# Seven half-depth products in place of eight for the value and gate tiles of a first FFN

**Trace summary.** One profiled execution on the slowest core, in us unless ns is written; L12 is line 12 of the kernel. 1 busy time (PEld: TensorE's weight loads), 2 busy tenths in 40 slices (PEclk: granted clock), 3 DMA queues, 4 the chain that ended last, 5 costly groups with the idle time before them and its releaser, 6 DMA issues.

```text
span 1074.6 us, 13684 instructions; the slowest of 8 cores (1065.9 to 1074.6 us)
## 1 busy us (share of the span) xinstructions
PE 1033.8 (96%) x5544; PEld 890.8 (83%) x5544; DVE 484.9 (45%) x828; ACT 249.9 (23%) x375; POOL 120.7 (11%) x231
## 2 busy tenths in 40 slices
PE   7999999999999999999999999999977898899997
PEld 5888888888888888888888888788866898899997
DVE  6442444435474766523323264765463763322202
ACT  5421111111111111112222244455331011220000
POOL 6300003800000000000000021111363000000000
PEclk8999999999999999999999999999999879999999
DMA  9152232223335445452455566566257978868830
GB/s 279 56 147 64 64 101 64 62 69 89 89 73 138 113 108 144 95 124 69 139 186 161 152 177 176 175 177 176 89 159 242 299 247 266 269 214 287 279 105 22
DMA packets 71727, 159.65 MB, mean 149 GB/s; under 512 B 20336, under 2 KB 30064, under 8 KB 71152
## 3 DMA queue, kind: packets, MB, share of 16 engines
q1 hardware_dynamic: 69936, 156.40, 49.8%
q10 hardware_dynamic: 1728, 2.38, 0.6%
HBM read 137.42 MB, written 23.43 MB: 150 GB/s over the span
## 4 chain that ended last, share of the span: by engine, by line
PE 85%; DVE 6%; DMA 4%; ACT 2%; SPq 1%; issue 1%; POOL 0%; ACTq 0%; POOLq 0%; DVEq 0%
PE bank L384 22%; PE bank L386 21%; PE bank L385 21%; PE bank L1344 8%; PE bank L1370 4%; PE bank L960 3%; PE bank L1254 2%; DVE split_parts_sb L379 1%; PE bank L1285 1%; DVE z_parts_sb L482 1%; DMA u_dram<-x_reg_sb 1%; DMA z_own_sb<-w_own 1%; SPq L1055 1%; PE bank L1071 1%; DVE x_reg_sb L625 1%
## 5 line engine op out<-in xcount | busy, mean ns | idle before, releaser
L384 PE MATMUL bank<-z_parts_sb,split_parts_sb 128*128 128x512 f32 x704 | 277.0, 393 | 6.9 <-DVE z_parts_sb L482 4.8
L386 PE MATMUL bank<-z_parts_sb,split_parts_sb 128*128 128x512 f32 x704 | 275.0, 391 | 0.0
L385 PE MATMUL bank<-z_parts_sb,split_parts_sb 128*128 128x512 f32 x704 | 274.9, 390 | 0.0
L379 DVE TENSOR_TENSOR split_parts_sb<-raw_reg_sb,split_parts_sb 128x1024 fp32r<-128x1024 f32 x121 | 146.2, 1248 | 125.9 <-ACT split_parts_sb L374 124.7
L374 ACT ACTIVATE split_parts_sb<-raw_reg_sb 128x1024 fp32r<-128x1024 f32 x121 | 123.5, 1051 | 302.6 <-PE bank L386 294.3
L384 PEld LDWEIGHTS bank<-z_parts_sb,split_parts_sb 128*128 128x128 f32 x704 | 132.5, 188 | 39.4 <-DVE z_parts_sb L482 5.7
L386 PEld LDWEIGHTS bank<-z_parts_sb,split_parts_sb 128*128 128x128 f32 x704 | 132.7, 189 | 28.0
L385 PEld LDWEIGHTS bank<-z_parts_sb,split_parts_sb 128*128 128x128 f32 x704 | 132.8, 189 | 26.7
L384 PE MATMUL bank<-split_parts_sb 128*128 128x512 f32 x352 | 138.0, 392 | 2.6 <-DVE acc_reg_sb L605 2.6
L385 PE MATMUL bank<-split_parts_sb 128*128 128x512 f32 x352 | 137.7, 391 | 0.0
L386 PE MATMUL bank<-split_parts_sb 128*128 128x512 f32 x352 | 137.6, 391 | 0.0
(11 more groups left out here) (269 smaller groups left out, 1004.1 us busy)
## 6 DMA issues: line engine op xcount, KB each, us to landing
raw_reg_sb<-w_prefix SPq DMA_DIRECT2D x92, 512.0 KB, 5.3
split_own_sb<-w_own SPq DMA_DIRECT2D x48, 512.0 KB, 5.3
z_own_sb<-w_own SPq DMA_DIRECT2D x40, 512.0 KB, 5.7
raw_reg_sb<-hid_dram SPq DMA_DIRECT2D x33, 512.0 KB, 4.8
hid_dram<-hid_reg_sb SPq DMA_DIRECT2D x44, 256.0 KB, 2.0
tables_dram<-acc_reg_sb SPq DMA_DIRECT2D x12, 512.0 KB, 5.7
hid_reg_sb<-w_own SPq DMA_DIRECT2D x10, 512.0 KB, 5.7
x_reg_sb<-x SPq DMA_DIRECT2D x8, 512.0 KB, 12.3
```

The costliest lines, as they stand in the source:

```text
L379: tt(lo, w_raw[p.at % RAW_SLOTS], hi.bitcast(F32), ALU.subtract).then_inc(w_ready, 1)
L384: nc.tensor.matmul(out, lh, rh_, start=first, stop=False)
L385: nc.tensor.matmul(out, lh, rl, start=False, stop=False)
L386: return nc.tensor.matmul(out, ll, rh_, start=False, stop=last)
```

**Starting point.**

| what | value |
|---|---|
| time, median of 3 runs | 1076.64 us |
| profiled execution, its time | 1076.4 us |
| profiled execution, its span | 1074.6 us |
| TensorE busy | 1033.8 us, 96% |
| VectorE / ScalarE / GpSimd busy | 484.9 / 249.9 / 120.7 us |
| moved by DMA | 159.65 MB, 149 GB/s |

**Reference program.**

```python
def rms_norm(x, g):
    y = x * rsqrt(mean(x * x, axis=-1, keepdims=True) + EPS)
    return y * g

def swiglu(h, w_in, w_out):
    a, b = split(h @ w_in, 2, axis=-1)        # value, gate
    return (silu(a) * b) @ w_out

h = x + 0.5 * rms_norm(swiglu(rms_norm(x, ffn1_pre_g), ffn1_w_in, ffn1_w_out), ffn1_post_g)
```

**Modification.** The products of value and gate with both blocks form a 2x2 product of matrices over two halves of the depth: W = [VA's two halves; gate's two halves], Z = [block 0, block 1] by upper and lower half. Strassen's form (Winograd's variant) takes seven products P1 to P7 of half depth (4 tiles) in place of eight, 84 matmuls a hidden tile. GpSimd forms the sums of weights (SA, SB), and of z (T1 to T4, T1 on VectorE). Since the sums join both blocks, x is normalised before it is split. Products are added up in the banks, and ScalarE copies P1, P1+P6 and P1+P6+P7 out on the way. The first four hidden tiles do P1 and P2 ahead. Weights are loaded into the ring of split pairs itself, and x is loaded a second time for the residual. The diff, cut to its core (memory places, waits, renumbered statistics and the order on ScalarE are left out):

```diff
+PRODUCTS = {"P1": ("VA", 0, "B11", "x"), "P2": ("VA", 1, "B21", "y"), "P6": ("SA", 1, "T2", "x"), "P5": ("SA", 0, "T1", "w"),
+            "P7": ("SB", 0, "T3", "x"), "P4": ("GA", 1, "T4", "x"), "P3": ("SB", 1, "B22", "w")}
...
+def first_order():
+    order = [(p, h) for h in range(PROLOG) for p in ("P1", "P2")]
+    for h in range(HT):
+        before = [("P4", h - 1), ("P3", h - 1)] if h else []
+        if h >= PROLOG:
+            order += [("P1", h), ("P2", h), *before, ("P6", h), ("P5", h), ("P7", h)]
+        else:
+            order += [("P6", h), *before, ("P5", h), ("P7", h)]
+    return order + [("P4", HT - 1), ("P3", HT - 1)]
+FIRST = first_order()
...
+        def normalise(dve, b, m):
+            dve.wait_ge(x_loaded[4 * b + m // 2], 16)
+            dve.wait_ge(row_done, b + 1)
+            stt(xin[b][:, m, :], xin[b][:, m, :], vec(V_PRE1 + m), row_in[b], ALU.mult, ALU.mult).then_inc(zt_done, 1)
+        def dve_t1(dve, k):
+            dve.wait_ge(zt_done, DT + k + 1)
+            tt(op_raw["T1"][:, k, :], xin[1][:, k, :], xin[0][:, k, :], ALU.subtract).then_inc(t1_done, 1)
+        def pool_t2(pool, k):
+            pool.wait_ge(zt_done, DT + HALF + k + 1)
+            pool.wait_ge(t1_done, k + 1)
+            nc.gpsimd.tensor_tensor(op_raw["T2"][:, k, :], xin[1][:, HALF + k, :], op_raw["T1"][:, k, :], ALU.subtract
+                                    ).then_inc(t_sums, 1)
...
+        def pool_t4(pool, k):
+            pool.wait_ge(op_ready, op_index("T2", k))
+            nc.gpsimd.tensor_tensor(op_raw["T4"][:, k, :], xin[0][:, HALF + k, :], op_raw["T2"][:, k, :], ALU.subtract
+                                    ).then_inc(t_sums, 1)
...
+        def act_op_hi(act, o, k):
+            if o == "T1":
+                act.wait_ge(t1_done, k + 1)
+            elif o[0] == "T":
+                act.wait_ge(t_sums, t_sum(o, k))
+            else:
+                act.wait_ge(zt_done, {"B11": k, "B21": HALF + k, "B22": DT + HALF + k}[o] + 1)
+            if o == "B22" and k == 0:
+                act.wait_ge(s_done, 8)
+            hi_made(nc.scalar.activation(op_hi[o][:, k, :], op_source(o, k), ACT.Copy), (o, k))
+        def dve_op_lo(dve, o, k):
+            wait_hi(dve, (o, k))
+            if o == "T1":
+                dve.wait_ge(t_sums, t_sum("T2", k))
+            tt(op_lo[o][:, k, :], op_source(o, k), op_hi[o][:, k, :].bitcast(F32), ALU.subtract).then_inc(op_ready, 1)
...
-        def pe_in(pe, h):
...
-                pe.wait_ge(w_ready, p.at + 1)
-                if h:
-                    pe.wait_ge((ta_done, tb_done)[q], 2 * (h - 1) + b + 1)
-                for k in range(DT):
-                    if h == 0 and q == 0:
-                        pe.wait_ge(z_ready, DT * b + k + 1)
-                    mm = three((A, B)[q][b][:, :], tile_of(p, k), (z_hi[b][:, k, :], z_lo[b][:, k, :]), k == 0, k == DT - 1)
-                    if k == DT - 1:
-                        mm.then_inc(pe_block, 1)
-                    if (q, b, k) in between:
...
+        def pool_sums(pool, h):
+            value, gate = raw_early[h] if h < 2 else w_raw[raw_load(h, "S") % 2], pair_raw[PAIR["GA", h].slot]
+            sa, sb_ = PAIR["SA", h], PAIR["SB", h]
+            lo, hi = slice(0, BW), slice(BW, 2 * BW)
...
+            if sa.after:
+                pool.wait_ge(pe_block, sa.after)
+            op(pair_raw[sa.slot][:, lo], gate[:, lo], gate[:, hi], ALU.add).then_inc(s_done, 1)
+            pool.wait_ge(s_done, 4 * h + 1)
+            op(pair_raw[sa.slot][:, hi], pair_raw[sa.slot][:, lo], value[:, lo], ALU.subtract).then_inc(s_done, 1)
+            if sb_.after:
+                pool.wait_ge(pe_block, sb_.after)
+            op(pair_raw[sb_.slot][:, lo], value[:, lo], gate[:, lo], ALU.subtract).then_inc(s_done, 1)
+            pool.wait_ge(s_done, 4 * h + 2)
+            op(pair_raw[sb_.slot][:, hi], value[:, hi], pair_raw[sa.slot][:, hi], ALU.subtract).then_inc(s_done, 1)
...
+        def dve_va(dve, h):
+            p = PAIR["VA", h]
+            wait_hi(dve, p)
+            tt(pair_lo[p.slot], w_raw[raw_load(h, "A") % 2], pair_hi[p.slot].bitcast(F32), ALU.subtract).then_inc(va_ready, 1)
...
+        def dve_sa(dve, h):
+            p = PAIR["SA", h]
+            wait_hi(dve, p)
+            dve.wait_ge(s_done, 4 * h + 4)
+            pair_made(tt(pair_lo[p.slot], pair_raw[p.slot], pair_hi[p.slot].bitcast(F32), ALU.subtract), p)
...
+        def pe_product(pe, what, h):
+            kind, half, o, where = PRODUCTS[what]
+            pair = PAIR[kind, h]
...
+            else:
+                wait_piece(pe, pair)
+            if what == "P1" and h >= PROLOG:
+                pe.wait_ge(hid0_done, h - 3 if h < PROLOG + 2 else h - 1)
+            if what == "P2" and h >= 2:
+                pe.wait_ge(c11_done, h - 1 if h <= PROLOG else h)
+            if what in ("P1", "P2") and 1 <= h < PROLOG:
+                pe.wait_ge(std_done, 2)
+            if what == "P6":
+                pe.wait_ge(p1_done, h + 1)
+            if what == "P5":
+                pe.wait_ge(row_done, 2)
...
+            if what == "P7":
+                pe.wait_ge(u2_done, h + 1)
+            if what == "P4":
+                pe.wait_ge(u3_done, h + 1)
+            if what == "P3":
+                pe.wait_ge(c22_done, h + 1)
+            for k in range(HALF):
+                if h == 0:
+                    pe.wait_ge(op_ready, op_index(o, k))
+                mm = three(bank_[:, :], tile_of(pair, HALF * half + k), (op_hi[o][:, k, :], op_lo[o][:, k, :]),
+                           what in ("P1", "P2", "P5") and k == 0, k == HALF - 1, onto=what not in ("P1", "P2", "P5"))
+                if h == 0 and what == "P1":
+                    stat_tile(pe, 1, HALF + k)
+                if h == 0 and what == "P2" and k == 1:
+                    pe_spread_in(pe, 1)
+            mm.then_inc(pe_block, 1)
+        def act_p1(act, h):
+            act.wait_ge(pe_block, DONE["P1", h])
+            wait_place(act, h, 0)
+            nc.scalar.activation(place_of(h, 0), x_bank(h)[:, :], ACT.Copy).then_inc(p1_done, 1)
+        def dve_c11(dve, h):
+            dve.wait_ge(p1_done, h + 1)
+            dve.wait_ge(pe_block, DONE["P2", h])
+            tt(place_of(h, 0), place_of(h, 0), y_bank_in(h)[:, :], ALU.add).then_inc(c11_done, 1)
...
+        def act_u2(act, h):
+            act.wait_ge(pe_block, DONE["P6", h])
+            if h:
+                act.wait_ge(c12_done, h)
+            nc.scalar.activation(u2, x_bank(h)[:, :], ACT.Copy).then_inc(u2_done, 1)
+        def act_u3(act, h):
+            act.wait_ge(pe_block, DONE["P7", h])
+            if h:
+                act.wait_ge(hid1_done, h)
+            nc.scalar.activation(u3, x_bank(h)[:, :], ACT.Copy).then_inc(u3_done, 1)
+        def dve_c22(dve, h):
+            dve.wait_ge(u3_done, h + 1)
+            tt(u3, u3, W[h % 2][:, :], ALU.add).then_inc(c22_done, 1)
+        def dve_hid0(dve, h):
+            dve.wait_ge(silu0, h + 1)
+            dve.wait_ge(pe_block, DONE["P4", h])
+            tt(place_of(h, 0), place_of(h, 0), x_bank(h)[:, :], ALU.mult).then_inc(hid0_done, 1)
+        def dve_c12(dve, h):
+            dve.wait_ge(u2_done, h + 1)
+            dve.wait_ge(pe_block, DONE["P3", h])
+            wait_place(dve, h, 1)
+            tt(place_of(h, 1), u2, W[h % 2][:, :], ALU.add).then_inc(c12_done, 1)
...
+        def dve_hid1(dve, h):
+            dve.wait_ge(silu1, h + 1)
+            dve.wait_ge(c22_done, h + 1)
+            tt(place_of(h, 1), place_of(h, 1), u3, ALU.mult).then_inc(hid1_done, 1)
...
+            for p in PIECES_A[3:]:
+                if p.what == "hid" and p.i == (0, 4):
+                    for b in range(NB):
+                        sp.wait_ge(pe_block, DONE["P6", HT - 1])
+                        sp.dma_start(xres[b], a["x"][b]).then_inc(xres_loaded[b], 16)
...
+            for k in range(HALF):
+                normalise(dve, 1, k)
+                dve_t1(dve, k)
+                if k == 1:
+                    dve_va(dve, 2)
+                if k == 2:
+                    dve_c11(dve, 0)
+            normalise(dve, 1, 4)
+            normalise(dve, 1, 5)
+            dve_va(dve, 3)
+            normalise(dve, 1, 6)
+            normalise(dve, 1, 7)
+            dve_c11(dve, 1)
+            dve_sa(dve, 0)
+            for k in range(HALF):
+                dve_op_lo(dve, "T2", k)
+            dve_c11(dve, 2)
+            for k in range(HALF):
+                dve_op_lo(dve, "T1", k)
+            dve_sb(dve, 0)
+            dve_c11(dve, 3)
+            for k in range(HALF):
+                dve_op_lo(dve, "T3", k)
+            dve_ga(dve, 0)
+            dve_sa(dve, 1)
+            for k in range(HALF):
+                dve_op_lo(dve, "B22", k)
+            dve_c22(dve, 0)
+            for k in range(HALF):
+                dve_op_lo(dve, "T4", k)
+            for h in range(1, PROLOG):
+                dve_sb(dve, h)
+                dve_hid0(dve, h - 1)
```

(165 more changed lines are left out.)

676 lines of the change are left out of this document (388 added, 288 removed).

**Predicted.** TensorE was taken to bound the first part. From 1076.6 us, 59.7 saved, 25 for the later start and 5 for stalls and reload gave 1047; 1045 us was forecast as slow passes might ease, range 1030 to 1060.

**After the run.** The edit cost 2.8% of the run time.

| | time, us | against the kernel before |
|---|---|---|
| before | 1077.04 (median of 4 runs) | |
| after | 1108.32 (median of 4 runs, 1106.41 to 1109.07) | 1.0285, interval 1.0266 to 1.0303 |

The change costs 31 us; 1045 us were forecast. Times are medians of all executions and ratios leave out those in which one die of the chip was slowed, which befell most executions of the experiment with the norm left out, so that it has no ratio and is read on six cores of its trace.

What follows compares the result with a forecast made beforehand.

Steps and rivals of the forecast that it cites:

- save 264 of 2112 matmuls: First part: Strassen's form needs 1848 matmuls, not 2112; those dropped lie on the path at 0.226 us each, gaining 59.7 us.
- The work itself also fits: One 19 us pass over a hidden tile: VectorE's 7.8 us beside table preparation and GpSimd's 6 us of sums keep up.
- P7 waits for a copy of P6 ... behind preparation work in the same queues: 4 us of stalls: First part's passes: P7 waits for P6's copy and P4 for P7's, behind queued preparation, costing 4 us in all.
- 17 to 34 us later; I take 25: Start: norm, tiles, sums and splits now precede the products, moving their virtual start to 42 to 59 us; 25 us charged.
- The slow passes that I took over from the trace of before: Start: VectorE's passes assumed at 1.41 us a tile and 1.89 us a weight split, perhaps easing after GpSimd's squares.
- 1 us for the reload of x: Second load of x: charged 1 us, within the 5 us added to the sum.
- The strongest way to a slower time: First part: GpSimd's sums slow VectorE, 13 us a pass become 25, it bounds; end near 1110 us; slower given 0.05.

**Why the prediction was wrong.**

**What was right.** Seven products of half depth save 264 of 2112 matmuls in the first part, and each of them is worth what was said: a pass over a hidden tile went from 21.76 to 19.04 us, 59.8 us over 22 passes. The work itself also fits, as was argued: VectorE was busy 107 of 200 us between 100 and 300 us, and a pass without a stall runs at TensorE's speed.

**The main cause, and the step that failed: "P7 waits for a copy of P6 ... behind preparation work in the same queues: 4 us of stalls".** The chain was named and its size was wrong by ten: 39.7 us were lost in the 17 passes after the start. In hidden tiles 14, 16 and 18 VectorE's list has the inputs of the next mixing table ahead of the pass's own sums, and those inputs wait for transposes that TensorE makes only behind P6. VectorE stands 11.2 us on TensorE; then it does the preparation; ScalarE's copy of P1+P6 waits for it, and P7 waits for the copy. TensorE thus waits for itself by way of two engines, 10 us at a time, and runs at the half clock (0.50 in the window from 350 to 360 us) when it starts again. Each of these passes is 13.0 to 14.1 us longer on the slowest core. Moving the transposes from behind P6 to behind P1, four products earlier, and nothing else, took the kernel from 1.0285 to 0.9972 of the time before (1078.03 us in the median). By the ratios that is 33.7 us, more than the whole slowdown of 31 us, and the loss in the passes fell to 7.6 us. I had priced the preparation by its busy time and not looked at what it waits for.

In the kernel before the same wait did no harm (what waited for what between 100 and 510 us: total us, times, longest):

```profile
DVE sq_sb L647 <- PE bank L874: 18.8, 3, 6.3
```

VectorE stood 6.3 us three times for the transposes there too, but what stood behind it, the gates' eviction, hung on the same point of TensorE's program. The Trainium skill's "PSUM — Partial Sum Buffer", Engine vs sequencer instructions, says that the queues of ScalarE, VectorE and GpSimd are strictly first in, first out; the trace agrees, with C11, the sum of P1 and P2, at 352.1 us though its inputs were there some 18 us before.

**A second step that failed: the products begin "17 to 34 us later; I take 25".** Reckoned back from the end of the pass of hidden tile 3, less the matmuls up to there, the products begin 39.1 us later than before (62.9 against 23.9 us), over my range. T4, the last operand to be split, was ready at 95.7 us, not at 75 to 92. The prediction says that the norm comes first but gives it no time of its own. With the norm's statistics left out of the start, the pass of hidden tile 3 ended 18.9 us sooner. The norm holds the first product back to 26.7 us; the statistics of block 1 were mixed into P1 at the half clock, and VectorE stood 7.4 us for them. The slow passes that I took over from the trace of before were there (1.7 us for a split beside GpSimd, 0.69 us alone), but moving 12 sums from GpSimd to VectorE won only 6.0 us of the kernel's time (1102.09 us, ratio 1.0229) and 3.1 us of the start. What the other 20 us of the late start are made of stays open.

**A third: "1 us for the reload of x".** The output product's beginning lost 15.5 us, where before it lost 0.7. Its first loads were issued at 531.7 us, 0.8 us after TensorE had finished the first part, behind the last table's stores, a wait of 6.4 us for them to land, and eight convolution reads. In the kernel before the first load of hidden tiles went out at 467.8 us, some 41 us ahead of the end of the part; the prediction had no term for that order. With the first three loads put ahead of those stores the kernel took 1105.32 us, and the gap moved to the next loads. With the transposes behind P1 and nine loads ahead of the stores a gap of 6.8 us came at 545 us, behind the reload of x, at 340 GB/s, and the kernel took 0.9973, the same as with the transposes alone. How the gap splits between order and bandwidth isn't settled, and no run took the reload away.

**The strongest way to a slower time** was given as 1110 us, and 1108 came out, but that the two are close is luck: it had VectorE bound through the whole part by GpSimd's sums. With all those sums in place and only the transposes moved, the loss in the passes fell to 7.6 us.

The sum, as measured: -59.8 + 39.1 + 39.7 + 14.9 = +34, less some 5 us that a gap of before gives back, and 31 in the medians. With the transposes moved it stands at -59.8 + 39.1 + 7.6 + 12.5 - 5 = -5.6; the cores' mean at the end of the FFN's output product is 750.0 us against 755.5.

**What to carry to other kernels.**

When a change gives an engine's results a new consumer, go through every queue on the way and ask of each instruction ahead of it what *it* waits for; side work that waits on the critical engine did no harm in the kernel before, where all behind it waited for the same point, and cost 33.7 us here, where it did not. Price a new start by the first moment at which every engine's list can run, not by busy times, and count what must now precede the first product. A saving on the bound engine is worth its size only in the passes that stay bound: here 59.8 us were saved and 93.7 us lost at three joints.

**What the runs showed of the hardware.**

- TensorE's granted clock fell to 0.50 at about 12 us with the engine nearly always busy by the profile, on one-column products (64 of them in 9.7 us), and stayed there to 43 us. With eight plain float32 products of 128x512 among them the clock came back at different times on different cores: on two it was 1.00 from 32 to 40 us, on the slowest it was still 0.50 from 48 to 56 us. P1 of tile 0, with one-column products mixed in, took 12.0 us at 0.50 and 6.7 us at 1.00.
- A VectorE pass with both inputs in SBUF took 0.69 us alone and 1.6 to 1.8 us beside GpSimd's sums; one with an input from a bank kept 0.68 us in the midst of them. The Trainium skill's "SBUF — State Buffer", Who interferes with whom, says that a VectorE instruction with two SBUF inputs contends with a GpSimd instruction that reads SBUF; the trace agrees, with 1.6 to 1.8 us beside GpSimd against 0.69 us alone.
